# Encoder step: pooling mixer moved into the mixers' stage, gates and w_out made one stage

### Which function is being tuned?

```
h = rmsnorm(x); z = h @ w_in                       # 1024 columns
y_pool: 4 groups of 128 columns, windows 2/4/8/16:
        pooled = window_sum / count - current;  y = (pooled @ w_pool[g]) * pool_scale
y_ssm:  S5 scan over z[..., 512:]; y = gelu(y); y = y * sigmoid(y @ w_glu + b_glu)
x = x + concat(y_pool, y_ssm) @ w_out
mk, mv = rmsnorm(mem) @ w_k, ... @ w_v             # memory keys and values
x = x + cross_attention(rmsnorm(x), mk, mv) @ w_o  # q = h @ w_q
x = x + relu(rmsnorm(x) @ w_up)^2 @ w_down;  y = rmsnorm(x)
```

### What was edited?

Window sums and pool products go into the mixers' stage, in eight half slabs of 64 chunks (the second half of each group with the 8 streams); each half slab's history is loaded a second time from `scr_z`, shifted by one chunk, where ScalarE copied it before. To make room, the weight ring has 4 slots instead of 8, the injection and output matrices come in eighths instead of quarters, out_ps has 2 banks instead of 3, and keys and values leave in pieces. Gates and w_out become one stage, in which the gated values stay on the chip and are split there. In the stages of w_o and w_q each of the eight weight slices has a landing slot of its own.

```diff
-def mixers_and_memory(...):
+def mixers_memory_and_pools(...):
-        WR = 8
+        WR = 4
-        kv = sb("kv", [P, 2, 2, D]);  out_ps = ps("out", [P, 3, 512])
+        kv = sb("kv", [P, 2, 512]);   out_ps = ps("out", [P, 2, 512])
...
+                def load_ext(s):                       # sync queue
+                    m, half = divmod(s, 2)
+                    if s >= 2:
+                        sp.wait_ge(pooled_ok, s - 1)
+                    z = scr["z"][m]
+                    first = HC * half
+                    sp.dma_start(ext[:, s % 2, HIST:EX, 0:HC], z[:, :, first:first + HC]).then_inc(ext_in[s % 2], 16)
+                    skip = 0 if half else 1
+                    sp.dma_start(ext[:, s % 2, 0:HIST, skip:HC], z[:, 1:STEP, first + skip - 1:first + HC - 1]).then_inc(ext_in[s % 2], 16)
...
+                load_inj(6)
                 store_outputs(0)
+                load_inj(7)
+                load_toep(2)
+                load_ext(4)
+                load_outm(4)
+                load_ext(5)
+                load_outm(5)
+                load_ext(6)
                 store_outputs(1)
+                load_toep(3)
+                load_ext(7)
+                load_outm(6)
+                load_outm(7)
...
+                def scaled(s, i):                      # ScalarE
+                    m, half = divmod(s, 2)
+                    if i == 0 and s:
+                        act.wait_ge(pool_st, 16 * s)
+                    act.wait_ge(pool_mm, 4 * s + i + 1)
+                    ...
+                    nc.scalar.activation(pst[:, 4 * i:4 * i + 4], got[:, :, 0:HC], ACT.Copy, scale=scale[:, m:m + 1]).then_inc(pool_ok, 1)
+                    if i == 3:
+                        act.wait_ge(pool_ok, 12 * m + (12 if half else 4))
+                        act.dma_start(scr["c"][0:STEP, :, m, HC * half:HC * half + HC].rearrange("j p c -> p j c"), pst[:]).then_inc(pool_st, 16)
...
+                states(0)                              # VectorE
+                windows(0)
+                windows(1)
+                states(1)
+                windows(2)
+                windows(3)
+                states(2)
+                windows(4)
+                states(3)
+                windows(5)
+                windows(6)
+                windows(7)
...
                 for g in range(QG, 2 * QG):            # TensorE
                     output(g)
                     memory_slices(16 + g, 17 + g)
-                turn_keys()
+                    pool_product(3 + g // 4 - 2, g % 4)
                 for g in range(2 * QG, 4 * QG):
                     output(g)
+                    if g < 28:
+                        pool_product(5 + g // 4 - 4, g % 4)
...
-def mixer_outputs(nc, outer, io, scr):
+def gate_and_output_projection(nc, outer, io, scr):
...
+                for k in range(4):                     # sync queue
+                    sp.dma_start(raw[:, k], w[k]).then_inc(raw_in[k], 16)
+                load_pools(0)
+                load_block(2)
+                for k in range(4, KD):
+                    sp.dma_start(raw[:, k], w[k]).then_inc(raw_in[k], 16)
...
+                def source_halves(t):                  # ScalarE; VectorE makes the low parts
+                    act.wait_ge(c_in[t % 2], 16 * (t // 2 + 1))
+                    if t >= 2:
+                        act.wait_ge(mm, t - 1)
+                    nc.scalar.activation(s_hi[:, t % 2, 0:4], c[:, t % 2], ACT.Copy).then_inc(shi_ok, 1)
+                    act.wait_ge(out_ok, 4 * (t // 2 + 1))
+                    nc.scalar.activation(s_hi[:, t % 2, 4:8], v[:, t // 2 % VR, :, t % 2 * NC:t % 2 * NC + CH], ACT.Copy).then_inc(shi_ok, 1)
...
+                gate_products(0)                       # TensorE
+                gate_products(1)
+                gate_products(2)
+                multiply(0)
+                pe.wait_ge(ident_ok, 1)
+                for t in range(1, TILES):
+                    multiply(t)
+                    turn(t - 1)
+                    if t % 2 and t // 2 + 3 < NB:
+                        gate_products(t // 2 + 3)
+                turn(LAST)
...
 def output_projection / query_projection:
-        raw = sb("raw", [P, 2, D])
+        raw = sb("raw", [P, KD, D])
-                    if k >= 2:
-                        sp.wait_ge(wlo_ok, k - 1)
-                    sp.dma_start(raw[:, k % 2], w[k]).then_inc(raw_in[k % 2], 16)
+                    sp.dma_start(raw[:, k], w[k]).then_inc(raw_in[k], 16)
```

More of the change, by code:

```diff
@@ L739, in mixers_and_memory @@
         lastp = sb("lastp", [PAIRS, 2, P])
-        WR = 8
+        WR = 4
         wring = sb("wring", [P, WR, 512])
-        kv = sb("kv", [P, 2, 2, D])
-        kT = sb("kT", [P, KD, MEM])
+        kv = sb("kv", [P, 2, 512])
+        kT = sb("kT", [P, 2, MEM])
+        ext = sb("ext", [P, 2, EX, HW])
+        sums = sb("sums", [P, 2, EX - 1, HW])
+        pooled = sb("pooled", [P, STEP, HW])
+        pst = sb("pst", [P, STEP, HC])
+        pst_own = sb("pst_own", [P, 4, STEP, STREAMS])
+        count = sb("count", [P, 4, STEP])
+        wp = sb("wp", [P, 4, P])
+        scale = sb("scale", [P, 4])
+        hist = sb("hist", [STREAMS * HIST, DP])
+        past_own = sb("past_own", [P, 4, STREAMS * HIST])
+        own = sb("own", [P, 4, P])
+        tail = sb("tail", [P, 4, HIST])
+        tails, tailp = hist, wring[0:HIST, 0]
         inj_ps = ps("inj", [P, 2, 512])
-        out_ps = ps("out", [P, 3, 512])
+        out_ps = ps("out", [P, 2, 512])
         misc = ps("misc", [P, 512])
         kv_ps = ps("kv", [P, 2, 512])
+        pool_ps = ps("pool", [P, 512])
         ident0, ident_ok, zero_ok = sem("ident0"), sem("ident"), sem("zero")
-        inj_in, u_in, outm_in, toep_in = ([sem(f"{n}{i}") for i in range(4)] for n in ("inj_in", "u_in", "outm_in", "toep_in"))
+        inj_in, outm_in = ([sem(f"{n}{i}") for i in range(2)] for n in ("inj_in", "outm_in"))
+        u_in, toep_in = ([sem(f"{n}{i}") for i in range(4)] for n in ("u_in", "toep_in"))
         h0_in = sem("h0_in")
@@ L755, in mixers_and_memory @@
         w_in, w_free = [sem(f"w_in{i}") for i in range(WR)], sem("w_free")
[L756 to L766, removed]
+        kv_ok, kT_tr, kT_ok, kv_st, kT_st = sem("kv"), sem("kT_tr"), sem("kT"), sem("kv_st"), sem("kT_st")
+        ext_in = [sem(f"ext_in{i}") for i in range(2)]
+        wp_in, hist_in, own_in, scale_in = (sem(n) for n in ("wp_in", "hist_in", "own_in", "scale_in"))
+        hist_tr, hist_ok, cnt_ok, pooled_ok, pool_mm, pool_ok, pool_st = (
+            sem(n) for n in ("hist_tr", "hist", "cnt", "pooled", "pool_mm", "pool", "pool_st"))
+        tail_tr, tail_ok = sem("tail_tr"), sem("tail")
+        LEFT = lambda s: HC if s % 2 == 0 else HW
+        PASS_STORES = (1, 1, 2, 2)
         with nc.Block() as block:
@@ L802, in _ @@
-                load_inputs(2)
-                load_outputs(1)
-                load_inputs(3)
-                store_outputs(0)
[L806 to L809, removed]
+                load_toep(0)
+                sp.dma_start(own[:], scr["zs"]).then_inc(own_in, 16)
@@ new lines, in _ @@
+                load_ext(0)
+                load_inj(2)
+                load_ext(1)
+                load_inj(3)
+                sp.dma_start(wp[:], io["w_pool"][0].rearrange("m c d -> c m d")).then_inc(wp_in, 16)
+                sp.dma_start(scale[:], io["pool_scale"][0].rearrange("(m p) -> p m", p=P), allow_slow_non_contiguous=True).then_inc(scale_in, 16)
+                load_outm(1)
+                load_u(2)
+                load_u(3)
+                load_inj(4)
+                load_toep(1)
@@ L835, in _ @@
                 nc.gpsimd.memset(toep[:, :, :, 0:P], 0.0).then_inc(zero_ok, 1)
+                for m in range(4):
+                    w = 2 << m
+                    for j in range(w - 1):
+                        nc.gpsimd.memset(count[:, m, j:j + 1], w / (j + 1))
+                    ins = nc.gpsimd.memset(count[:, m, w - 1:STEP], 1.0)
+                ins.then_inc(cnt_ok, 1)
                 for n in range(WR, 4 * KD):
@@ L841, in _, with injections @@
             def _(act):
-                def injections(Q):
-                    for q in range(QP * Q, QP * Q + QP):
+                def injections(first, last):
+                    for q in range(first, last):
                         act.wait_ge(inj_mm, q + 1)
@@ L855, in memory_pass @@
                     m, a = divmod(i, 2)
+                    cols = slice(a * 512, (a + 1) * 512)
                     act.wait_ge(w_free, (i + 1) * KD)
+                    if i:
+                        act.wait_ge(kv_st, 16 * sum(PASS_STORES[:i]))
+                    if i in (1, 2):
+                        act.wait_ge(kT_tr, 2 * i)
                     for t in range(2):
-                        nc.scalar.activation(kv[:, m, t, a * 512:(a + 1) * 512], kv_ps[:, t], ACT.Copy).then_inc(kv_ok, 1)
@@ new lines, in _ @@
+                act.wait_ge(hist_tr, 1)
```

(217 more changed lines are left out.)

443 lines of the change are left out of this document (216 added, 227 removed).

### What did one profiled run look like?

One profiled execution on the slowest core, in us unless ns is written; L12 is line 12 of the kernel. 1 busy time (PEld: TensorE's weight loads), 2 busy tenths in 40 slices (PEclk: granted clock), 3 DMA queues, 4 the chain that ended last, 5 costly groups with the idle time before them and its releaser, 6 DMA issues.

```text
span 2973.3 us, 37751 instructions
## 1 busy us (share of the span) xinstructions
PE 2758.0 (93%) x14679; PEld 2426.0 (82%) x14679; DVE 1315.7 (44%) x2105; ACT 805.8 (27%) x1586; POOL 89.7 (3%) x233
## 2 busy tenths in 40 slices
PE   7998977799799699799699999999999999999997
PEld 7986657588589677688599999999998999999996
DVE  5872508322300554322444444444456444444454
ACT  4221115322311444222321212222223222222221
POOL 0003100000000000000000000000000000000000
PEclk9999998899899899899899999999999999999999
DMA  5346557555531642554611111111115111111101
GB/s 161 119 138 192 175 135 203 178 184 183 188 92 49 233 168 94 183 184 156 240 43 43 42 42 42 42 42 43 42 65 185 57 44 46 52 48 48 45 29 57
DMA packets 201953, 320.38 MB, mean 108 GB/s; under 512 B 31997, under 2 KB 143165, under 8 KB 200252
## 3 DMA queue, kind: packets, MB, share of 16 engines
q1 hardware_dynamic: 197116, 305.89, 31.2%
q0 software_dynamic: 4736, 13.11, 1.4%
HBM read 220.49 MB, written 98.47 MB: 107 GB/s over the span
## 4 chain that ended last, share of the span: by engine, by line
PE 49%; DVE 1%; DMA 1%; SPq 0%; POOL 0%; issue 0%; ACT 0%; POOLq 0%; DVEq 0%; ACTq 0%
PE s_ps_up L83 8%; PE s_ps_up L81 8%; PE s_ps_up L82 8%; PE s_ps_dn L82 8%; PE s_ps_dn L83 8%; PE s_ps_dn L81 8%; DVE s_xs L2270 1%; DMA s_xs<-scr_h 1%; DMA s_up_raw<-in_w_up_dram 0%; DVE s_xs L2256 0%; POOL s_stat L2139 0%; SPq L2104 0%; DMA s_dn_raw<-scr_h 0%; DVE s_up_lo L2228 0%; DVE s_h_lo L2261 0%
## 5 line engine op out<-in xcount | busy, mean ns | idle before, releaser
L81 PE MATMUL s_ps_up<-s_h_hi,s_up_hi 128*128 128x384 f32 (+1 forms) x1536 | 502.2, 327 | 21.9 <-DVE s_h_lo L2306 21.9
L83 PE MATMUL s_ps_up<-s_h_hi,s_up_lo 128*128 128x384 f32 (+1 forms) x1536 | 502.0, 327 | 0.0
L82 PE MATMUL s_ps_up<-s_h_lo,s_up_hi 128*128 128x384 f32 (+1 forms) x1536 | 501.7, 327 | 0.0
L2256 DVE TENSOR_TENSOR s_xs<-s_xs,s_ps_dn 128x1024 f32<-128x1024 f32 x272 | 331.9, 1221 | 321.3 <-PE s_ps_dn L83 321.3
L81 PE MATMUL s_ps_dn<-s_dn_hi,s_a_hi 128*128 128x512 f32 x1088 | 424.7, 390 | 6.9 <-DVE s_xs L2256 6.9
L83 PE MATMUL s_ps_dn<-s_dn_hi,s_a_lo 128*128 128x512 f32 x1088 | 425.8, 391 | 0.0
L82 PE MATMUL s_ps_dn<-s_dn_lo,s_a_hi 128*128 128x512 f32 x1088 | 425.8, 391 | 0.0
L2166 ACT ACTIVATE s_r<-s_ps_up 128x384 f32<-128x384 f32 (+1 forms) x192 | 90.7, 474 | 1085.1 <-PE s_ps_up L83 1085.1
L81 PEld LDWEIGHTS s_ps_up<-s_h_hi,s_up_hi 128*128 128x128 f32 x1536 | 290.3, 189 | 25.8 <-issue 22.1
L2241 DVE SCALAR_TENSOR_TENSOR s_r<-s_ps_up,s_r 128x384 f32<-128x384 f32 (+1 forms) x192 | 102.3, 535 | 440.5 <-ACT s_r L2166 440.5
L82 PEld LDWEIGHTS s_ps_up<-s_h_lo,s_up_hi 128*128 128x128 f32 x1536 | 290.3, 189 | 3.7
(11 more groups left out here) (312 smaller groups left out, 3972.3 us busy)
## 6 DMA issues: line engine op xcount, KB each, us to landing
s_up_raw<-in_w_up_dram SPq DMA_DIRECT2D x32, 1024.0 KB, 5.5
s_dn_raw<-in_w_down_dram SPq DMA_DIRECT2D x32, 1024.0 KB, 4.9
scr_x<-s_x SPq DMA_DIRECT2D x34, 512.0 KB, 2.7
scr_h<-s_ht SPq DMA_DIRECT2D x34, 512.0 KB, 3.0
s_x<-in_x_prompt_dram SPq DMA_DIRECT2D x32, 512.0 KB, 4.9
s_s<-scr_c SPq DMA_DIRECT2D x17, 512.0 KB, 4.3
s_t_in<-scr_h SPq DMA_DIRECT2D x17, 512.0 KB, 3.9
s_s<-scr_o SPq DMA_DIRECT2D x17, 512.0 KB, 4.5
```

The costliest lines, as they stand in the source:

```text
L81: nc.tensor.matmul(out, w_hi, x_hi, start=first, stop=False)
L82: nc.tensor.matmul(out, w_hi, x_lo, start=False, stop=False)
L83: return nc.tensor.matmul(out, w_lo, x_hi, start=False, stop=last)
L2256: nc.vector.tensor_tensor(xs[:, t], xs[:, t], dn_ps[:, bank].rearrange("p a n -> p (a n)"), ALU.add).then_inc(sum_ok, 1)
```

### How long did it take before?

| | |
|---|---|
| time, median of 3 | 2974.15 us (2971.3 to 2975.55) |
| profiled execution | 2975.49 us, span 2973.3 us |
| TensorE busy | 2758.0 us (93%) |
| VectorE busy | 1315.7 us (44%) |
| ScalarE busy | 805.8 us (27%) |
| DMA | 320.38 MB, 201953 packets, 31997 of them under 512 B |

### What happened to the run time?

The edit cost 1.1% of the run time.

The changed kernel takes 3007.96 us (median of 4 runs, 2998.56 to 3010.18), the kernel before in the same measurement 2974.85 us: a ratio of 1.0107, 95% interval 1.0083 to 1.0130. It is 33 us slower, where 25 us of gain were forecast. The profiled execution has a span of 3007.2 us against 2973.3.

A forecast was written before the change was run, and what follows sets the result against it. TensorE was taken to bound the kernel where the change acts. The terms, 0 - 26 - 8 - 2 - 4 + 15 = -25 us, gave 2949 us, with 2925 to 2972 in 8 of 10 cases.

The forecast's parts named there:

- I put 15 us on them: Mixers' stage: slab loads, 256 B pool stores, smaller ring and buffers, and a chained store add stalls of 15 us.
- The sum of zero for the moved pool products: 64 pool matmuls move from one stage into the full mixers' stage: about 15 us leave and 15 come.
- three blocks of gate products cover the loading and splitting of w_out: Merged gates and w_out stage: gate products hide w_out's loading and splitting; 26 us off, emptying of the old stage included.
- the seam: Between gates and w_out, where TensorE waits 20.3 us for w_lo: it goes, 26 us off.
- 8 for the window sums: Gate stage: the window sums leave it, where TensorE waits 5.3 us for them; 8 us off.
- The small terms: Wait after the mixers' stage 2 us off at most, later w_o stage 4 us off, query stage's wait kept.
- The first seam: After the mixers' stage: the 25.7 us history wait becomes one for w_glu and its split; 2 us off at most.
- The way to the other side: Mixers' stage: small pieces and in-order queue starve TensorE by 60 us instead of 15, about 2994 us; slower 0.09.

### Why was the prediction wrong?

The prediction said 2949 us, a gain of 25, and the kernel took 3007.96, a loss of 33.

**The main cause.** In the last part of the mixers' stage TensorE waits once, for 1.70 us at 414 us, for window sums of a slab that VectorE has not finished. The granted clock falls from 1.00 to 0.50 (of its two levels, from 2.4 to 1.2 GHz), and stays there for the 79 us to the end of the stage, though the records show TensorE busy in 10.00 of 10 us. An output group takes 4.36 us instead of 2.40. With the order of the products and of the loads mended so that no wait of over 0.33 us is met between 400 and 450 us, and the same work, the stage ended 36.3 us earlier and the kernel took 2975.82 us, level with the kernel before (ratio 1.0009, 0.9999 to 1.0019). With nothing but a wait of 2.6 us added to the kernel before, one output group later in the list, the clock fell in the same way, and that kernel went from 2975.51 to 3003.58 us.

The Trainium skill, "TensorE: Matmul & The Clock Gate", section "HAM oscillation — how this bites in real kernels", tells of a kernel whose products throttle again at each wait for data. The trace agrees on the fall (1.00 to 0.50 at the wait of 1.70 us); the waits that the section tells of are longer, 3 to 5 us, and here the shorter one was enough.

**The step that failed: "I put 15 us on them", the new stalls of the mixers' stage.** They were weighed as idle time, the length of each wait. Moved products and stalls together were forecast to make that stage 30 us longer; it became 66.0 us longer. With the order mended and the clock held up it was 29.8 us longer (it ended at 459.2 us against 429.4), close to the forecast. What the forecast left out is the 36.3 us between the two, and they are nearly all clock: the waits that TensorE met in the stage's last 80 us are 1.70 us in all.

**The sum of zero for the moved pool products**, 15 us out of one stage and 15 into another, held at the full clock as far as it was measured: in the kernel with the mended order an output group with a pool product took 2.83 to 2.89 us where one without took 2.41, some 14.5 us for the 32 products. That leaves about 15 of the 29.8 us for the new stalls. What the products gave back in the stage that they left was not measured apart.

**The merged stage, the second step that failed: "three blocks of gate products cover the loading and splitting of w_out".** The cover held, but the term was too large. The stage was to give 26 us for the seam, 8 for the window sums and 15 for the pool products, 49 in all, and gave 30.0 (308.4 us became 278.4). The seam itself went, as forecast: the 20.3 us of waits for w_lo are gone. But TensorE waits 14.0 us for gates, in seven waits, which the prediction had put at nothing: ScalarE has the square and the copies of a tile ahead of the gates in its list, and only two banks take gate products. With the gates put first, on top of the mended order of the mixers' stage, that stage took 264.1 us instead of 282.6 with the mended order alone, 44.3 less than the two stages before, and the kernel 2957.18 us (ratio 0.9939, 0.9921 to 0.9957). So the order of ScalarE's list makes up most of the missing 19 us. It worked in two ways, which were not measured apart: 8.9 us less of waits for gates, and a clock that without the waits was at 1.00 in places where it had been at 0.83.

**The small terms.** The first seam gave 2.5 us where 2 were forecast. In the w_o stage the waits for w_lo went from 18.4 to 13.7 us with eight landing slots, 4.7 us where 4 were forecast; other stages lost as much, and all that follows the merged stage came out 0.4 us longer. The query stage kept its wait, 17.1 and 17.0 us.

**The way to the other side** was named, and with its price: the mixers' stage held up by 60 us instead of 15, because small transfers and chained waits starve TensorE. The stage was longer by 66 us; less the 15 that were forecast for moved work that is 51 us, so the size came out near, and a wait for another engine was the trigger. But the reason was another: TensorE was not starved, it was slow. The DMA share was 0.07 to 0.59 while the clock was at 0.50 from 450 us on, and 1.04 to 1.20 from 410 to 440 us in the kernel with the mended order, whose clock was 1.00 there.

**Left open.** Why the output products do not raise the clock, while stretches with injections and 128x512 products do, in the changed kernel at 372 us and with sixteen added passes at 425 us. Output products have 136 columns, eight of the fourteen passes of a group use 64 rows, and each pass needs a weight load (7.7 of 10 us in the records); which of these counts was not tried. Nor was it tried which waits leave the clock alone: 1.70 us dropped it, 1.05 and 0.99 us earlier in the same stage, among 128x512 products and injections, did not.

### What carries over to other kernels?

A wait on TensorE can cost far more than its length where only small products follow it: in this kernel 1.70 us cost some 36. So look at the granted clock behind each wait, and where it falls, price the work at half speed to the next run of dense products, or to the end of the stage. New work with a dependence on another engine is better put where dense products follow, or with a slack of a few groups, and the queue that feeds a stage is read again for the speed that the mended stage will have, since loads that were early enough for a slow tail were 7.3 us late for a fast one. In a merged stage, each engine's list has to put first what another engine waits for: four sigmoids moved ahead of three operations were worth 18.6 us, part of them clock.

### What did the runs show of the hardware?

- TensorE can stay at a granted clock of 0.50 for 79 us while the records show it busy in 10.00 of 10 us; the same products, coming at 1.00, kept it at 1.00 (410 to 450 us in the kernel with the mended order).
- Added work can save time: with four passes of 128x512 products, their results unused, at each of three places, the kernel took 2987.47 us instead of the 3007.96 of the change.
- The length of a single wait does not settle whether the clock falls: it stayed at 1.00 behind waits of 1.05 us (changed kernel, 338 us) and 0.98 us (with the unused products at three places, 439 us), and fell at the last of three waits of 0.89, 0.83 and 0.83 us in the kernel with the mended order (455 us).
- The sync queue took 13.10 us to issue sixteen stores of 68 KB in the kernel whose last pool products were placed later, and 3.78 and 3.99 us for eight each in the one with the mended order, at a DMA share of 0.87 to 1.20 in both. Why was not tried.
